# One tile's index work moved a period ahead in the indexed attention of a prompt

### What is the reference?

```python
def dsa_core(q, qi, wi, t_pos, kidx, gather_kv, rel_bias, n_keep):
    b, t = q.shape[:2]
    f32 = jnp.float32
    s_pos = jnp.arange(kidx.shape[1])
    rel = jax.nn.relu(jnp.einsum('bthd,bsd->bths', qi.astype(f32), kidx.astype(f32)))
    score = jnp.einsum('bths,bth->bts', rel, wi.astype(f32)) * (IDX_HEADS * IDX_DIM) ** -0.5
    score = jnp.where(s_pos[None, None, :] <= t_pos[None, :, None], score, NEG)
    _, idx = lax.top_k(score, n_keep)
    k_sel, v_sel = gather_kv(idx)
    dist = t_pos[None, :, None] - idx
    bias = rel_bias[t5_bucket(dist)].reshape(b, t, n_keep, N_KV_HEADS, GQA).transpose(0, 1, 3, 4, 2)
    qg = q.reshape(b, t, N_KV_HEADS, GQA, HEAD_DIM)
    logits = jnp.einsum('bthgd,btnhd->bthgn', qg, k_sel).astype(f32) * HEAD_DIM ** -0.5 + bias
    p = masked_softmax(logits, (dist >= 0)[:, :, None, None, :])
    o = jnp.einsum('bthgn,btnhd->bthgd', p, v_sel.astype(f32))
    return o.reshape(b, t, A_Q).astype(q.dtype)

def even_project(h, w_in, q_norm, k_norm):
```

### Which lines change?

Index scores are now made a period before their selection: in period p the kernel normalises, turns and scores tile p + 1, selects for tile p, and runs the heads of tile p - 1. Index matmuls stand at head steps 3, 5, 7 and 9, their weighing on VectorE a step later. Two rounds of the selection follow each of the steps 0 to 9, the other eleven step 10. The queries are turned at the end of a period, the keys at step 2 of it. There are three score buffers in place of two. The PSUM bank shared by the transposes, the index matmuls and the features is handed over by one pair of counting semaphores (`side_filled`, `side_read`). The loads of the convolution's rows are issued at another point of the loop (`load_conv(t - 1)` in step t). In `AttendUnits` the exponentials are written over the logits, and the tile `prob` is gone.

```diff
-            last = pe.transpose(self.t_ps[:, j, :], self.prob[n % 2][:, j * P:(j + 1) * P], ident[:, :])
+            last = pe.transpose(self.t_ps[:, j, :], self.lg[n % 2][:, j * P:(j + 1) * P], ident[:, :])
...
     def largest(self, dve, n, width):
         dve.wait_ge(self.lg_summed, n + 1)
         if n >= 2:
-            dve.wait_ge(self.exp_done, n - 1)
+            dve.wait_ge(self.p_transposed, n - 1)
...
     def exponentials(self, act, n, width):
         act.wait_ge(self.lg_masked, n + 1)
-        if n >= 2:
-            act.wait_ge(self.p_transposed, n - 1)
         if n >= 4:
             act.wait_ge(self.o_scaled, n - 3)
-        act.activation(self.prob[n % 2][:, 0:width], self.lg[n % 2][:, 0:width], ACT.Exp, bias=self.nmax[:, n % 2:n % 2 + 1],
+        act.activation(self.lg[n % 2][:, 0:width], self.lg[n % 2][:, 0:width], ACT.Exp, bias=self.nmax[:, n % 2:n % 2 + 1],
                        scale=-1.0, accum_out=self.sum[:, n % 4:n % 4 + 1]).then_inc(self.exp_done, 1)
...
-        score = [tile_of(nc, c, f"score{i}", [P, P + SEQ]) for i in range(2)]
+        score = [tile_of(nc, c, f"score{i}", [P, P + SEQ]) for i in range(3)]
...
-            return score[t % 2][:, P:P + width(t)] if selects(t) else causal(t)
+            return score[t % 3][:, P:P + width(t)] if selects(t) else causal(t)
 
         def near_of(t):
-            return score[t % 2][:, t * P:(t + 2) * P] if selects(t) else far_mask[:, 896 - P:896 + P]
+            return score[t % 3][:, t * P:(t + 2) * P] if selects(t) else far_mask[:, 896 - P:896 + P]
+
+        STEPS = NH + 3
+
+        def index_at(k):
+
+            return (k - 3) // 2 if k in (3, 5, 7, 9) else None
...
                 def index(t, i):
                     for j, (a, b) in enumerate(parts(t)):
-                        act.wait_ge(idx_summed, index_before(t, i) + j + 1)
+                        filled()
                         if j == 0 and i >= 2:
                             act.wait_ge(score_step, IDXH * sum(selects(s) for s in range(t)) + i - 1)
                         act.activation(rel[i % 2][:, a:b], side[:, 0:b - a], ACT.Relu).then_inc(idx_relu, 1)
+                        act.wait_ge(idx_relu, index_before(t, i) + j + 1)
+                        act.sem_inc(side_read, 1)
...
-                for t in range(TILES + 1):
-                    u, first = t - 1, (t - 1) * NH
-                    if t < TILES:
-                        prepare(t)
-                    if t:
-                        att.exponentials(act, first, width(u))
-                    if t < TILES:
-                        turned(t)
-                    for k in range(1, NH + 1):
-                        if t and k < NH:
+                        act.wait_ge(cat_copied, 2 * u + i + 1)
+                        act.sem_inc(side_read, 1)
+
+                prepare(0)
+                turned_keys(0)
+                turned_queries(0)
+                for p in range(TILES + 1):
+                    u, first, ahead = p - 1, (p - 1) * NH, p + 1
+                    for k in range(STEPS):
+                        if p and k < NH:
                             att.exponentials(act, first + k, width(u))
-                        if t:
-                            att.copy_turned(act, first + k - 1, t)
-                        if selects(t) and k <= IDXH:
-                            index(t, k - 1)
-                    if t:
+                        if p and 1 <= k <= NH:
+                            att.copy_turned(act, first + k - 1, p)
+                        if ahead < TILES:
+                            if k == 0:
+                                prepare(ahead)
+                            if k == 2:
+                                turned_keys(ahead)
+                            if selects(ahead) and index_at(k) is not None:
+                                index(ahead, index_at(k))
+                    if p:
                         features(u)
+                    if ahead < TILES:
+                        turned_queries(ahead)
...
+                def free_side():
+                    n = next(fill)
+                    if n:
+                        pe.wait_ge(side_read, n)
...
-                for t in range(TILES + 1):
-                    if t:
-                        one(t - 1, 0)
-                    if t < TILES:
-                        turn(t)
-                    for k in range(1, NH + 2):
-                        if t:
-                            one(t - 1, k)
-                        if selects(t) and k <= IDXH:
-                            index(t, k - 1)
-                    if t:
-                        features(t - 1, index_before(min(t + 1, TILES)))
+                        pe.wait_ge(cat_T, 2 * u + i + 1)
+                        pe.sem_inc(side_filled, 1)
+
+                turn_keys(0)
+                turn_queries(0)
+                for p in range(TILES + 1):
+                    ahead = p + 1
+                    for k in range(STEPS):
+                        if p:
+                            one(p - 1, k)
+                        if ahead < TILES:
+                            if k == 2:
+                                turn_keys(ahead)
+                            if selects(ahead) and index_at(k) is not None:
+                                index(ahead, index_at(k))
+                    if p:
+                        features(p - 1)
+                    if ahead < TILES:
+                        turn_queries(ahead)
...
-                for t in range(TILES + 1):
-                    u, n = t - 1, width(t)
-                    if t < TILES:
-                        prepare(t)
-                    if t:
-                        one(u, 0)
-                        one(u, 1)
-                    if selects(t):
-                        for i in range(IDXH):
-                            weigh(t, i)
-                            one(u, 2 + i)
-                        top.begin(dve, step, picked, mask_of(t), n)
-                        for b in top.BITS:
-                            top.round(dve, step, picked, b, n)
-                            if b % 5 == 0 and b:
-                                one(u, 12 - b // 5)
-                        top.finish(dve, step, picked, mask_of(t), n)
-                        step(dve.tensor_scalar(mask_of(t), top.flag[:, 0:n], -NEG, NEG, ALU.mult, ALU.add), picked)
-                        step(dve.tensor_tensor(mask_of(t), mask_of(t), causal(t), ALU.add), mask_made)
-                    else:
-                        if t < TILES:
-                            dve.sem_inc(mask_made, 1)
-                        if t:
-                            for k in range(2, NH + 3):
-                                one(u, k)
+                squares(0)
+                normalise(0)
+                for p in range(TILES + 1):
+                    u, ahead, n = p - 1, p + 1, width(p)
+                    rounds = iter(top.BITS)
+                    if p < TILES and not selects(p):
+                        dve.sem_inc(mask_made, 1)
+                    if selects(p):
+                        top.begin(dve, step, picked, mask_of(p), n)
+                    for k in range(STEPS):
+                        if p:
+                            one(u, k)
+                        if ahead < TILES:
+                            if k == 0:
+                                squares(ahead)
+                            if k == 1:
+                                normalise(ahead)
+                            if selects(ahead) and k and index_at(k - 1) is not None:
+                                weigh(ahead, index_at(k - 1))
+                        if selects(p):
+                            for b in itertools.islice(rounds, 2 if k < STEPS - 1 else None):
+                                top.round(dve, step, picked, b, n)
+                    if selects(p):
+                        top.finish(dve, step, picked, mask_of(p), n)
+                        step(dve.tensor_scalar(mask_of(p), top.flag[:, 0:n], -NEG, NEG, ALU.mult, ALU.add), picked)
+                        step(dve.tensor_tensor(mask_of(p), mask_of(p), causal(p), ALU.add), mask_made)
```

More of the change, by code:

```diff
@@ L12 @@
+import itertools
 from contextlib import ExitStack
@@ L930, in __init__ @@
         self.biased = [tile_of(nc, c, f"biased{i}", [P, P + 1024]) for i in range(2)]
-        self.prob = [tile_of(nc, c, f"prob{i}", [P, 1024]) for i in range(2)]
         self.probT = [tile_of(nc, c, f"probT{i}", [P, 8, P]) for i in range(2)]
@@ L1097, in _ @@
                 for buf in (qTz[0][:, :, :], qTz[1][:, :, :], att.biased[0][:, :], att.biased[1][:, :], score[0][:, 0:P],
-                            score[1][:, 0:P]):
+                            score[1][:, 0:P], score[2][:, 0:P]):
                     pool.memset(buf, 0.0).then_inc(cleared, 1)
@@ L1107, in stage_even_prompt @@
         names = signals(nc, c, "z_loaded conv_loaded normed kn_ready mean_made rms_made kid_copied v_copied wi_made q_T "
```

(91 more changed lines are left out.)

### What did one profiled run look like?

The page is one execution under the profiler, slowest core; times in us unless marked ns, Lnnn a source line. Parts: engine busy times, 40 slices in busy tenths (PEclk is TensorE's granted clock), DMA queues, the critical chain, the costliest instruction groups (busy, mean ns, idle before and its releaser), DMA issues. The chain is left out here.

```text
span 5133.8 us, 47163 instructions
## 1 busy us (share of the span) xinstructions
PE 3695.7 (72%) x15097; PEld 2214.3 (43%) x15098; DVE 1782.3 (35%) x3982; ACT 897.8 (17%) x1649; POOL 585.4 (11%) x812
## 2 busy tenths in 40 slices
PE   5699444455285899939969999334778657689994
PEld 1244223333143444424438888233556533334442
DVE  1200467763614111140016665344554311311113
ACT  0200221212001000020013332112343300100001
POOL 0000331114100000010011111012211110000001
PEclk8899566666677999969979999565788868789997
DMA  9621201001113796131211000131000031276563
GB/s 336 235 79 51 86 25 35 20 15 53 38 38 122 285 322 225 57 121 68 76 62 44 30 15 15 33 99 40 18 17 2 34 103 40 101 291 221 177 223 121
DMA packets 235819, 510.40 MB, mean 99 GB/s; under 512 B 29589, under 2 KB 86765, under 8 KB 234744
## 3 DMA queue, kind: packets, MB, share of 16 engines
q1 hardware_dynamic: 211676, 430.02, 24.3%
q0 software_dynamic: 16768, 52.57, 3.0%
q10 hardware_dynamic: 7180, 25.35, 1.3%
HBM read 439.13 MB, written 80.87 MB: 101 GB/s over the span
## 5 line engine op out<-in xcount | busy, mean ns | idle before, releaser
L762 PE MATMUL z_ps<-w_cols,featT 128*128 128x438 f32 (+1 forms) x1664 | 626.6, 537 | 4.0 <-PEq L113 4.0
L762 PEld LDWEIGHTS z_ps<-w_cols,featT 128*128 128x128 f32 x1664 | 315.3, 191 | 314.5 <-issue 314.5
L2280 PE MATMUL g_ps<-wg,xT 128*128 x736 | 327.6, 598 | 1.7 <-issue 0.8
L2297 PE MATMUL y_ps<-wd,hT 128*128 x736 | 326.8, 597 | 1.3
L2280 PE MATMUL u_ps<-wu,xT 128*128 x736 | 323.4, 592 | 0.0
L2337 DVE TENSOR_TENSOR hid<-sg,u_ps 128x512 f32<-128x512 f32 x46 | 31.6, 687 | 608.1 <-PE u_ps L2280 608.1
L787 DVE COPY z_cols<-z_ps 128x438 f32<-128x438 f32 (+1 forms) x52 | 32.1, 617 | 600.7 <-PE z_ps L762 502.0
L997 ACT ACTIVATE prob<-lg,nmax 128x128 f32<-128x128 f32 (+7 forms) x192 | 143.7, 748 | 484.5 <-DVE nmax L980 481.7
L846 PE MATMUL mix_ps<-w_out_cols,featT 128*128 128x512 f32 x512 | 221.9, 594 | 0.0
L2280 PEld LDWEIGHTS g_ps<-wg,xT 128*128 128x128 f32 x736 | 141.4, 192 | 179.8 <-issue 179.8
L2280 PEld LDWEIGHTS u_ps<-wu,xT 128*128 128x128 f32 x736 | 140.0, 190 | 175.8 <-issue 175.8
(11 more groups left out here) (742 smaller groups left out, 5776.0 us busy)
## 6 DMA issues: line engine op xcount, KB each, us to landing
wg<-in_w_expert_gate SPq DMA_DIRECT2D x32, 2048.0 KB, 8.3
wu<-in_w_expert_up SPq DMA_DIRECT2D x32, 2048.0 KB, 9.5
wd<-in_w_expert_down SPq DMA_DIRECT2D x32, 2048.0 KB, 9.9
w_ada<-in_w_ada SPq DMA_DIRECT2D x24, 2048.0 KB, 17.1
y_slots<-y_rows ACTq DMA_DIRECT2D x46, 512.0 KB, 8.0
cx<-z_even SPq DMA_DIRECT2D x24, 512.0 KB, 4.8
w_cols<-in_o_w_in SPq DMA_DIRECT2D x12, 886.0 KB, 6.7
z_odd<-z_cols SPq DMA_DIRECT2D x48, 221.5 KB
```

What stands on the lines that cost most here:

```text
L762: last = pe.matmul(acc[q % 4][:, 0:n], featT[:, k, m * P:(m + 1) * P], w[i % 2][:, k, 0:n], start=(k == 0), stop=(k == KC - 1))
L2280: last = pe.matmul(ps[:, :], xT[:, j, :], wt[:, ring, j, :].rearrange("p one f -> p (one f)"), start=(j == 0), stop=(j == KC - 1))
L2297: last = pe.matmul(y_ps[:, cols], hT[:, f, :], X.down[:, ring, f, cols] .rearrange("p one f -> p (one f)"), start=(f == 0), stop=(f == FC ...
```

### How fast was the old version?

| what | value |
|---|---|
| time before, median of 3 (lowest to highest) | 5140.11 us (5137.6 to 5141.79) |
| profiled execution, its own time | 5135.6 us |
| its span in the trace | 5133.8 us |
| busy: TensorE matmul / VectorE / ScalarE / GpSimd | 72% / 35% / 17% / 11% |
| granted TensorE clock, mean of the span | 0.814 |
| selection rounds of the prompt, all counts (L1034) | 186, 175.9 us, 608 to 1281 ns each |
| reduction of one head (L980), 896 columns | 1.09 us |
| scaling of one head (L1366) | 284 ns |
| first and last scaling of a head (L1366) | start at 564.1 and 1211.0 us |
| first and last selection count (L1034) | start at 613.4 and 1156.0 us |

### What did the forecast say?

VectorE was taken as busiest but not full, with index steps bound by TensorE. Six periods falling from 575 to about 486 us, less 8 us growth in the one before, saved 80 us: 5062 us, range 5025 to 5105.

### Faster or slower?

The edit saved 1.3% of the run time.

The changed kernel takes 5073.78 us, median of four runs (5069.54 to 5076.76), against 5139.86 us: a ratio of 0.9871, 95% interval 0.9854 to 0.9888, or 66 us less. Forecast were 5062 us, range 5025 to 5105.

What follows compares the result with a forecast made beforehand.

Steps and rivals of the forecast that it cites:

- lays 20 rounds beside the head steps: Even prompt stage, six widest periods: 20 selection rounds move beside head steps, no busy work goes away; about 575 us becomes 486.
- the steps with an index pass: Four head steps per period with index matmuls: TensorE-bound, 10.1 us each before; afterwards 6.9 us plus about 3.5.
- The dearer of two, not the sum: Each head step costs the larger of VectorE's about 5.2 us and TensorE's 6.9 us at the low clock.
- the named way to the other side: VectorE and TensorE wait for each other within each step, about 10 us; six periods about 600, kernel 5170; no separate chance.
- The sum of the periods: Six periods with over 256 keys: about 486 us against 575, scaled with width from the widest's count of about 95.
- The period before: The period ahead of the six widest in the even prompt stage: grows by about 8 us.
- The preparation: Squares, root and transposes leave the start of the period; no size given.
- Exponentials in place: Writing exponentials in place costs nothing, in the odd stage too: the logits awaited already stand behind that transpose on TensorE.

### Why was the prediction right, and where it was not?

**The main cause.** Forecast were 5062 us, measured 5073.78. (A period has eleven steps, 0 to 10, which take its eight heads through the engines; an index pass is one index head's matmuls and relu; the last scan is the start of the scan that nearly ends the last tile's selection, 1160.3 us before and 1087.6 with the change.) In the stage that the change touches, VectorE was idle 162.5 of 574.3 us, because it could not start a tile's selection rounds before that tile's index scores existed, and TensorE was meanwhile at index passes and heads. Making the scores a period ahead lets the rounds of one tile lie beside the index passes of the next. VectorE's idle time falls to 83.3 of 501.6 us, and the last scan comes 72.7 us earlier.

Two comparisons show it. With the passes at steps 3, 5, 7 and 9 and with 21 rounds at their old places, so that five rounds each follow two of the passes, the last scan comes at 1099.3 us and the kernel is at 0.9882 of the time before. With the same rounds and the passes at steps 2 to 5, where no rounds or one follow, it comes at 1137.7 us and the kernel is at 0.9955. That is 38.4 of the 72.7 us. With the passes at steps 3, 5, 7 and 9 but no rounds beside any step the gain is gone entirely (0.9998, last scan at 1167.6 us): neither work made ahead nor the spacing of the passes brings it alone.

**Which steps, not how many rounds.** The prediction said that the change "lays 20 rounds beside the head steps". The order before had 21 of its 31 rounds there already, between the last heads. What was missing beside rounds were the steps with an index pass; the prediction priced these (10.1 us each, bound by TensorE) but named the number of rounds as the gain.

**The rest of it.** From the old order to the run with passes at steps 2 to 5 the last scan moves by 22.6 us. VectorE's wait for the relu, 92.4 us before, is gone there, and its wait for logits is 103.7 instead of 41.6 us; the preparation and the place of the weighing differ too, and no run divides the 22.6 us. Spreading the rounds evenly, two a step, gives the last 11.7 us in the trace; in the measured times it is within the noise (0.9882 against 0.9871, intervals that overlap).

**The dearer of two, not the sum.** The prediction said that a head step would cost the dearer of VectorE's and TensorE's work, and that only waiting in turns could spoil it. Both were borne out. In the last period VectorE is busy 38.65 of the 41.00 us from 1014 to 1055 us, in which the eight heads' reductions lie, and TensorE's work lies under it. In the steps with an index pass it holds because each score is weighed a step after its matmuls. Weighed in the same step, VectorE waits 112.5 us for the relu, TensorE waits for VectorE behind the rounds, and the ratio is 0.9974: the named way to the other side, though it ends just short of the old time and not at 5170 us. (The sum of the two costs named, 5.2 and 6.9 us, would have been 12.1 us a step, not the stated 10.)

**The sum of the periods.** For the six periods 61, 66, 75, 89, 100 and 95 us were counted, 486 in all; the stretches measure 68.1, 76.1, 83.4, 92.4, 100.9 and 80.7, 501.6 in all. Two terms were mis-sized. The count had no preparation of the next tile on VectorE, 6.5 us in the 76.1 us stretch, and in narrow periods VectorE has little room for it: there it is busy 63.3 us. In the widest it took TensorE at its low clock, 6.9 us a step; from 1014 to 1055 us 0.82 was granted, steps took about 5.5 us (reductions that end 24.3, 29.8 and 35.4 us after the mask before), and VectorE was the dearer. The errors run against each other, so that the total is nearer than its parts: that is luck. The period before was to grow by 8 us; its last head is scaled at 588.6 instead of 579.5 us, 9 later. At the stage's end 76.6 us are gained, where 80 were forecast.

**From 76.6 us to the end.** That the rest of the kernel would keep the gain was assumed and not said. In the two traces 76.6 us at the stage's end have become 67.9 at the first `nsa_o` scaling of the odd layer (3527.8 and 3459.9 us), 66.5 at the next load of `s_gq` (4067.5 and 4001.0 us) and 63.6 at the end; the medians differ by 66. About 5 us of it go in the router, whose 226 matmuls take 24.77 instead of 19.54 us at a clock of 0.60 instead of 0.73. The other losses were not followed to a cause, and one trace of each kernel can't say that they always occur.

**The preparation.** The prediction said that it leaves the start of the period, with no price. In the new order its place is worth nothing: with squares, root, normalisation and the keys' transposes back at the start the kernel took 5065.21 us, 0.9865, although TensorE's wait for normalised queries and keys was back at 128.7 us. Of the 147.9 us of that wait before, 110.8 lie behind the five selections that precede another tile, and VectorE was busy 104.4 of them, at its last rounds, the mask and the preparation itself. The prediction showed this wait of an engine that is not the bottleneck beside VectorE's, as if it had a price. It carried no term, so the sum was not hurt.

**Exponentials in place.** Said to cost nothing. In the odd layer, which uses the same helper, the stretch from the first `nsa_o` scaling to the last is 533.3 us before (3527.8 to 4061.1) and 534.2 after (3459.9 to 3994.1). In the even layer no run has this part of the change alone.

**What was not foreseen.** Rounds now run while GpSimd does the convolution, and their last operation is held by it: 46.9 us for 186 of them, 29.8 before. With most of the convolution left out, the last scan comes 27.5 us earlier, part of which was there to be had before the change as well. This price is inside the 501.6 us.

### What carries over to other kernels?

Where one engine can't start a long serial job before another has delivered its input, making the input a period ahead pays only if the job's pieces then really lie beside the other engine's work: the same work ahead gave 66 us, 23 or none, by where the pieces stood. Put at least one step between asking for a result and using it; taking it in the same step gave back most of the gain. And ask of each long wait whether the engine that waits is one whose time counts: here TensorE's wait for the preparation could go from 34.4 to 128.7 us and the kernel was no slower.

### What did the runs show of the hardware?

A VectorE operation on one column can be held by GpSimd until GpSimd's operation ends. The last operation of a round, L1035, has two tensor inputs in SBUF, `top_drop` and `top_guess`. It takes 160 ns in the median and up to 1162 ns with the change; before, when no GpSimd operation overlapped any of them, 159 to 161 ns in all 186 cases. With the change 34 take over 165 ns, and each of these ends 14 to 22 ns after a GpSimd operation ends. In the timeline of the changed kernel:

```profile
1043.66 1.27 POOL L1205 TENSOR_TENSOR cat<-cx,bg 128x512 f32<-128x512 f32 x1
1043.94 0.08 DVE L1032 DVE_READ_ACCUMULATOR top_flag<-top_signed,top_guess 128x1 f32 x1
1044.31 0.64 DVE L1035 SCALAR_TENSOR_TENSOR top_guess<-top_drop,top_guess 128x1 uint32<-128x1 uint32 x1
1044.99 1.28 DVE L1032 TENSOR_SCALAR_CACHE_REDUCE top_flag<-top_signed,top_guess 128x1024 f32<-128x1024 f32 x1
```

GpSimd's operation ends at 1044.93 us, VectorE's at 1044.95. The operation ahead of it, L1034, has one tensor input and a column of scalars, and stays at 212 to 216 ns in all 186 cases, 44 of them beside a GpSimd operation. The Trainium skill says in "GPSIMD Engine Reference", section Specifications, that the interface to SBUF is shared with VectorE, with contention for instructions that have two SBUF inputs or run in a two-port mode. For the first kind this case's trace agrees: 160 ns against up to 1162. The short scaling `wi`, with a single tensor input, is held as well, up to 1183 ns against 170 with the convolution cut; whether it runs in such a mode no row here shows.
